# A new order for the opening of a two-block transformer kernel: identity, memory, weights, bias table

**Profiler page.** One profiled execution on the slowest core, in us unless ns is written; L12 is line 12 of the kernel. 1 busy time (PEld: TensorE's weight loads), 2 busy tenths in 40 slices (PEclk: granted clock), 3 DMA queues, 4 the chain that ended last, 5 costly groups with the idle time before them and its releaser, 6 DMA issues.

```text
span 1444.4 us, 22954 instructions
## 1 busy us (share of the span) xinstructions
PE 1416.0 (98%) x9851; PEld 1289.7 (89%) x9851; DVE 900.6 (62%) x1534; ACT 339.6 (24%) x714; POOL 107.5 (7%) x100
## 2 busy tenths in 40 slices
PE   8999999999999999999999999999999999999997
PEld 6886799999888599999988888988889998999986
DVE  2676587675287478867543877723678656766563
ACT  2245212100216221200155214443222102211100
POOL 3100011030100002022000000001000300010110
PEclk9999999999999999999999999999999999999999
DMA  9422457666332167567403333053334444355451
GB/s 316 155 86 94 174 200 270 224 243 233 117 117 89 59 241 266 208 220 255 178 8 111 117 117 117 4 178 129 117 107 152 151 143 149 111 162 161 156 190 39
DMA packets 125013, 222.48 MB, mean 154 GB/s; under 512 B 6105, under 2 KB 33009, under 8 KB 124657
## 3 DMA queue, kind: packets, MB, share of 16 engines
q1 hardware_dynamic: 123178, 218.19, 43.6%
q0 software_dynamic: 1184, 2.56, 0.5%
q10 hardware_dynamic: 551, 0.26, 0.1%
HBM read 218.91 MB, written 2.10 MB: 153 GB/s over the span
## 4 chain that ended last, share of the span: by engine, by line
PE 94%; DVE 4%; DMA 1%; ACT 1%; issue 0%; POOL 0%; DVEq 0%; ACTq 0%
PE acc L1660 62%; PE scr L1660 14%; PE pvw L1660 7%; PE ptb L1660 2%; PE scr L1741 1%; PE pvw L2180 1%; PE ptb L1750 1%; PE scr L2172 1%; PE ptb L2027 1%; PE scr L2150 1%; DMA ring<-in_w_down 1%; PE acc L1692 0%; DVE ring L1057 0%; PE pvw L1760 0%; PE pvw L1766 0%
## 5 line engine op out<-in xcount | busy, mean ns | idle before, releaser
L1660 PE MATMUL acc<-y,ring 128*128 128x256 f32 (+2 forms) x1360 | 250.4, 343 | 3.2 <-ACT y L800 2.4
L1660 PEld LDWEIGHTS acc<-y,ring 128*128 128x128 f32 (+1 forms) x1360 | 216.0, 191 | 28.2 <-issue 5.3
L1660 PE MATMUL acc<-x,ring 128*128 128x128 f32 (+1 forms) x960 | 160.9, 324 | 0.0
L1660 PEld LDWEIGHTS acc<-x,ring 128*128 128x128 f32 x960 | 144.6, 191 | 12.3 <-issue 1.0
L1660 PE MATMUL acc<-hid,ring 128*128 128x128 f32 x736 | 89.6, 276 | 1.3 <-DVE hid L1559 1.3
L1660 PEld LDWEIGHTS acc<-hid,ring 128*128 128x128 f32 x736 | 85.6, 192 | 1.5 <-DVE hid L1559 1.5
L1660 PE MATMUL acc<-ysq,ring 128*128 128x128 f32 (+1 forms) x592 | 84.7, 298 | 0.8 <-ACT ysq L776 0.8
L1660 PE MATMUL acc<-ring,big 128*128 128x512 f32 (+1 forms) x248 | 85.2, 492 | 0.0
L1660 PEld LDWEIGHTS acc<-ysq,ring 128*128 128x128 f32 x592 | 78.3, 192 | 4.4 <-ACT ysq L776 1.2
L1660 PEld LDWEIGHTS acc<-ring,big 128*128 128x128 f32 x248 | 46.4, 190 | 30.0 <-issue 26.7
L1057 DVE SCALAR_TENSOR_TENSOR ring<-ring,silc 128x512 f32<-128x512 f32 x84 | 71.2, 847 | 3.0
(11 more groups left out here) (420 smaller groups left out, 2553.6 us busy)
## 6 DMA issues: line engine op xcount, KB each, us to landing
ring<-in_w_in SPq DMA_DIRECT2D x24, 2048.0 KB, 8.6
ring<-in_w_up SPq DMA_DIRECT2D x16, 2048.0 KB, 7.9
ring<-in_w_down SPq DMA_DIRECT2D x16, 2048.0 KB, 8.0
ring<-in_ada_w SPq DMA_DIRECT2D x12, 2048.0 KB, 13.7
ring<-in_w_ffn_in SPq DMA_DIRECT2D x22, 1024.0 KB, 6.5
ring<-in_w_out SPq DMA_DIRECT2D x6, 2048.0 KB, 7.9
ring<-in_w_o_ssd SPq DMA_DIRECT2D x4, 2048.0 KB, 8.9
ring<-in_w_ffn_out SPq DMA_DIRECT2D x4, 2048.0 KB, 8.4
```

The lines of the kernel that those rows point to most:

```text
L1660: ins = pe.matmul(dst, w, m, start=start, stop=stop, skip_group_check=True)
```

**Timings so far.**

- median of three runs: 1441.73 us (1440.41 to 1445.18)
- profiled execution, its own time: 1446.58 us
- span of its profile: 1444.4 us
- TensorE matmul busy: 1416.0 us (98% of the span)
- VectorE busy: 900.6 us (62%)
- ScalarE busy: 339.6 us (24%)
- chain that ended last, TensorE's share: 94%
- granted TensorE clock, 0 to 100 us: 1.00

**Reference program.**

```python
def relative_bias_offsets(rel_bias, seq):
    offsets = jnp.arange(-(seq - 1), seq, dtype=jnp.int32)
    return rel_bias[t5_bucket(offsets)].T.astype(jnp.float32)
...
x = layer_norm(x, emb_ln_g, emb_ln_b)          # 256 tokens x 1024
mem @ w_mem_kv[l]                              # 256 x 1024 by 1024 x 512: keys (256), values (256)
x @ w_in[l] + b_in[l]                          # 1024 x 2304: conv, queries, keys, values, memory queries
```

**Modification.** The identity is loaded first, on the sync queue. VectorE zeroes the padded convolution buffer first, and TensorE multiplies those zeros five times (128x128 by 128x256) in place of the identity products. The memory's transposes fill four banks, two of them evicted by ScalarE and two by VectorE. Unit 0 arrives in two halves of four chunks; the keys and the first values are formed from chunks 0 to 3, then the bias table is made by one matmul (four rows, not four tables of 128 equal rows), then chunks 4 to 7 follow. The write of the bias table to DRAM broadcasts each row 128 times. Unit 1 is loaded after the small rows. The small product of the second block's bias coefficients moves from the opening into the first layer, behind its first projection unit, and what VectorE makes of it moves behind the convolution.

```diff
--- before.py
+++ after.py
@@ -45,7 +45,7 @@
 GROUPS = UP_UNITS + 2
 STEPS = 12
 DIFF_STEPS = 8
-HEAD_ACCS = 16
+HEAD_ACCS = 12
 
 
 LAYER_ROWS = {"b_in": (0, 18), "conv_b": (18, 2), "conv_ln_g": (20, 2), "conv_ln_b": (22, 2), "b_out": (24, 8),
@@ -286,7 +286,8 @@
         rs0 = sb("rs0", [P, TT])
         xtok = hid[:, 0:8, :].rearrange("p a b -> p (a b)").rearrange("p (t d) -> p t d", t=TT)
         mtok = hid[:, 8:16, :].rearrange("p a b -> p (a b)").rearrange("p (t d) -> p t d", t=TT)
-        offs = hid[:, 16:24, :].rearrange("p a b -> p (a b)").rearrange("p (h j) -> p h j", h=4)
+        offs = hid[0:4, 16:18, :].rearrange("p a b -> p (a b)")
+        blank = upad[:, :, :].rearrange("p a b -> p (a b)")
         strips = nc.dram_tensor("strips", (4 * P * 2 * T + T,), F32).ap()
 
 
@@ -335,6 +336,8 @@
 
 
         ident_in, ones_in = sem("ident_in"), sem("ones_in")
+        mem_half_in, warm_ready, mem_full, mem_copied, coef_full, coef_ready = map(sem, (
+            "mem_half_in", "warm_ready", "mem_full", "mem_copied", "coef_full", "coef_ready"))
         consts_in, x_in, mem_in, small_in, bias_out, bias_in = map(sem, (
             "consts_in", "x_in", "mem_in", "small_in", "bias_out", "bias_in"))
         loaded = [sem(f"loaded{i}") for i in range(RING)]
@@ -404,10 +407,13 @@
                 src = whole[l:l + 1, k0 * P:(k0 + kn) * P, c0:c0 + cn]
                 sp.dma_start(ring[:, s, 0:kn, 0:cn], src.rearrange("o (k p) n -> p (o k) n", p=P)).then_inc(loaded[s], 16)
 
+            sp.dma_start(ident[:, :], a["k_ident"]).then_inc(ident_in, 16)
             sp.dma_start(mtok, a["mem"][0].rearrange("(t p) d -> p t d", p=P)).then_inc(mem_in, 16)
-            layer_unit(0, 0)
+            sp.wait_ge(used, 1)
+            for i, arrived_half in enumerate((mem_half_in, loaded[0])):
+                src = a["w_mem_kv"][0, i * 4 * P:(i + 1) * 4 * P, :]
+                sp.dma_start(ring[:, 0, 4 * i:4 * i + 4, :], src.rearrange("(k p) n -> p k n", p=P)).then_inc(arrived_half, 16)
             sp.dma_start(xtok, a["x"][0].rearrange("(t p) d -> p t d", p=P)).then_inc(x_in, 16)
-            layer_unit(0, 1)
             for name, (r, n) in SHARED_ROWS.items():
                 src = a[name].rearrange("b (r p) -> (b r) p", p=P) if name == "c_2" else a[name].rearrange("(r p) -> r p", p=P)
                 sp.dma_start(prow[r:r + n, 2, :], src).then_inc(small_in, 16)
@@ -417,6 +423,7 @@
                 sp.dma_start(prow[32:33, 4, 64 * j:64 * j + 64], a["kidx_norm_2"].rearrange("(o d) -> o d", o=1))\
                     .then_inc(small_in, 16)
 
+            layer_unit(0, 1)
             layer_unit(0, 2)
             sp.dma_start(lam[:, :, 2:4], a["k_lam"]).then_inc(lam_in, 16)
             for i, name in enumerate(("lambda_q1", "lambda_k1", "lambda_q2", "lambda_k2")):
@@ -462,8 +469,9 @@
                 pool.dma_start(post[:, t:t + 1], positions[:, t * P:(t + 1) * P].rearrange("o p -> p o")).then_inc(pos_in, 16)
 
 
-            pool.wait_ge(drained, ACCS + 4)
-            pool.dma_start(strips[0:4 * P * 2 * T].rearrange("(h p j) -> p h j", p=P, h=4), offs).then_inc(bias_out, 16)
+            pool.wait_ge(drained, ACCS + 3)
+            pool.dma_start(strips[0:4 * P * 2 * T].rearrange("(h p j) -> h p j", p=P, h=4),
+                           offs.unsqueeze(1).broadcast_to([4, P, 2 * T])).then_inc(bias_out, 16)
             pool.wait_ge(bias_out, 16)
             for h in range(4):
                 for t in range(TT):
@@ -522,7 +530,6 @@
             act.sem_inc(o_drained, 1)
             act.sem_inc(ma_free, 2)
 
-            act.dma_start(ident[:, :], a["k_ident"]).then_inc(ident_in, 16)
             act.dma_start(tab1[:, :], a["rel_bias"]).then_inc(consts_in, 16)
             act.dma_start(oneh, a["k_onehot"]).then_inc(consts_in, 16)
             for name, (r, n) in LAYER_ROWS.items():
@@ -542,32 +549,30 @@
 
             act.preload_act_table_set("natural_log_exp_and_others")
 
-            for h in range(4):
-                b = full()
-                act.activation(offs[:, h, :], b[:, :, :], ACT.Copy).then_inc(drained, 1)
-            for j in range(4):
+            for j in (0, 2):
                 b = full()
                 act.activation(memT[:, 2 * j:2 * j + 2, :], b[:, :, :], ACT.Copy).then_inc(drained, 1)
+            b = full()
+            act.activation(offs, b[0:4, :, :].rearrange("p a b -> p (a b)"), ACT.Copy).then_inc(drained, 1)
 
             act.wait_ge(xnorm, 1)
             steps.link(act.activation(rs0[:, :], mv[:, :, 1], ACT.Ln, bias=LN_EPS))
             act.activation(rs0[:, :], rs0[:, :], ACT.Exp, scale=-0.5).then_inc(xnorm_exp, 1)
 
             act.wait_ge(zeroed, 2)
-            b = full()
-            for j, half in enumerate((slice(0, 64), slice(64, 128))):
-                ins = act.activation(kz[half, j, 4:6, :], b[half, :, :], ACT.Copy)
-            ins.then_inc(drained, 1)
+            for i in range(2):
+                b = full()
+                for j, half in enumerate((slice(0, 64), slice(64, 128))):
+                    ins = act.activation(kz[half, j, 4 + i, :], b[half, 0, :], ACT.Copy)
+                ins.then_inc(drained, 1)
 
             b = full()
             act.activation(pcol[:, 0:2, 0:127], b[:, :, 0:127], ACT.Copy).then_inc(drained, 1)
             for i, n in ((2, 123), (3, 128), (4, 33)):
                 b = full()
-                if i == 4:
-                    act.activation(coef[:, :], b[:, 1, 0:HEADS2], ACT.Copy)
                 act.activation(pcol[:, i, 0:n], b[:, 0, 0:n], ACT.Copy).then_inc(drained, 1)
 
-            act.wait_ge(drained, ACCS + 11)
+            act.wait_ge(drained, ACCS + 7)
             for j in range(4):
                 b = full()
                 for i in range(2):
@@ -671,6 +676,9 @@
                 for i in range(2):
                     ins = act.activation(ce[:, i, :], b[:, i, :], ACT.Exp, bias=lcol[:, i:i + 1], scale=-1.0)
                 ins.then_inc(drained, 1)
+                if l == 0:
+                    act.wait_ge(coef_full, 1)
+                    act.activation(coef[:, :], ptb[:, 0, 0:HEADS2], ACT.Copy).then_inc(coef_ready, 1)
 
                 for j in range(2):
                     b = full()
@@ -997,11 +1005,15 @@
             dve.sem_inc(mb_free, 2)
             dve.sem_inc(mc_free, 2)
             dve.sem_inc(mz_free, 1)
+            dve.memset(blank, 0.0).then_inc(warm_ready, 1)
             dve.memset(kz[64:128, 0, :, :], 0.0).then_inc(zeroed, 1)
             dve.memset(kz[0:64, 1, :, :], 0.0).then_inc(zeroed, 1)
-            steps.mark(dve.memset(upad[:, :, :], 0.0))
             dve.memset(sumcol[:, :], 1.0)
             dve.memset(pre[:, :, :, :], 0.0)
+            for m in range(2):
+                dve.wait_ge(mem_full, m + 1)
+                j = 2 * m + 1
+                dve.tensor_copy(memT[:, 2 * j:2 * j + 2, :], scr[m][:, :, :]).then_inc(mem_copied, 1)
 
             dve.wait_ge(x_in, 16)
             for t in range(TT):
@@ -1179,8 +1191,10 @@
             steps.link(tt(lam[:, :, 0], lam[:, :, 0], lam[:, :, 3], ALU.subtract))
             steps.link(ts(lam[:, :, 1], lam[:, :, 0], 1.0, None, ALU.add))
 
-            dve.wait_ge(drained, ACCS + 13)
-            tt(blk[:, :, :], groups[:, :, :], coef[:, :].unsqueeze(1).broadcast_to([P, 4, HEADS2]), ALU.mult).then_inc(blk_ready, 1)
+            def bias_block():
+
+                dve.wait_ge(coef_ready, 1)
+                tt(blk[:, :, :], groups[:, :, :], coef[:, :].unsqueeze(1).broadcast_to([P, 4, HEADS2]), ALU.mult).then_inc(blk_ready, 1)
 
             def bias_steps(ci):
                 if ci >= EARLY_BIAS:
@@ -1205,6 +1219,9 @@
                 dve.wait_ge(drained, done + 4)
                 steps.link(ts(ce, ce, 1.0, None, ALU.add))
                 steps.link(dve.reciprocal(ce, ce))
+                if l == 0:
+                    dve.wait_ge(warm_ready, 1)
+                    dve.wait_ge(coef_ready, 1)
                 steps.link(tt(upad[:, :, PAD:PAD + T], ca, ce, ALU.mult))
 
                 for c in range(2):
@@ -1219,6 +1236,7 @@
                         else:
                             steps.mark(ins)
                 if l == 0:
+                    bias_block()
                     dve.wait_ge(bias_in, 16 * 8)
                 for k in range(STEPS + 1):
                     if k < STEPS:
@@ -1683,28 +1701,47 @@
                 if t:
                     ins.then_inc(filled, 1)
 
+            pe.wait_ge(warm_ready, 1)
+            for _ in range(5):
+                pe.matmul(pvw[:, 0:2, :], blank[:, 0:P], blank[:, 0:T], start=True, stop=True)
             pe.wait_ge(ident_in, 16)
-            for _ in range(8):
-                pe.matmul(pvw[:, 0, :], ident[:, :], ident[:, :], start=True, stop=True)
-            pe.wait_ge(consts_in, 16 * 2)
-            for h in range(4):
-                b = head_bank()
-                pe.matmul(b[:, :, :], tab1[:, h:h + 1].broadcast_to([32, P]), oneh, start=True, stop=True)\
```

(52 more changed lines are left out.)

**After the run.** Slower: a run takes 1.5% more time than it did.

The changed kernel takes 1460.97 us (median; 1458.02 to 1479.17) against 1442.13 us before. The ratio of the mean times is 1.015, 95% interval 1.0108 to 1.0192; the medians give 1.013. It is slower by 19 us, where 11 us less was forecast. The profiled execution took 1458.02 us, its span 1456.2 us.

A forecast was written before the change was run, and what follows sets the result against it. TensorE was taken to bound the kernel. From 6.4 us, terms of 5.2 to 7.7, 0.9, 5.2, 0.9, 1.9 and 3.5 us put the projection 10 to 12.5 us earlier, giving 1431 us, between 1427 and 1436.5.

The forecast's parts named there:

- The opening: TensorE's work before the wide projection, which started at 40.05 us; forecast to end 10 to 12.5 us earlier.
- The sum: Opening on TensorE from 6.4 us: keys and values, bias product, parameter rows, x, last values; projection at 27.4 to 29.9 us.
- The memory's first half of weights: Load in the opening: first half of the memory's unit forecast at 9.8 us, the second at 13 us.
- The step that failed: From opening to end: whatever the opening loses, the end gains, since later transfers and VectorE's steps follow the projection.
- The rival that was named: Unit 1 and row loads come only near 38 us, waits at the convolution cost 2 us: 1442 us; chance of same 0.07.

**Why the prediction was wrong.**

**The main cause.** The bias table is written to DRAM from four neighbouring partitions, 128 copies of each row. That write takes 44.3 us instead of 10.7 us for the same 1 MB, and it holds up the loads that run beside it. The kernel before with this write alone took 1460.75 us, the changed kernel 1460.97 us; the changed kernel with the same table written from 128 partitions took 1435.16 us, under the 1442.86 us of the kernel before that was timed with it.

**The opening was forecast rightly.** The sum said that the wide projection would start at 27.4 to 29.9 us, 10 to 12.5 us earlier; it started at 27.89 us. The memory's first half of weights was there at 10.1 us, where 9.8 us was forecast. After the products of zeros TensorE was no longer slow: the 16 transposes of the memory took 1.94 us (6.89 to 8.83 us) where they took 3.6 us before, and the 16 of x take 1.9 us in both kernels. The granted clock of 1.00 that is given for 0 to 100 us of the kernel before does not speak against this: its trace has no record of the clock until 25.5 us (that of the changed kernel none until 6.7 us), and the view prints 1.00 where there is none. With the slow write alone put right, the changed kernel took 1435.16 us, inside the stated 1427 to 1436.5 us.

**The step that failed.** The prediction took it that what the opening gains, the end gains, because later transfers and VectorE's steps follow the projection. It has no term for the write of the bias table, though the change makes it broadcast four rows. It was the dearest line of the change. The write was issued at 21.3 us and had landed by 65.8 us, and loads that do not follow the projection came late with it: unit 2 landed at 55.8 us (TensorE waited 13.64 us for it), unit 3 at 75.6 us (2.98 us), and the last row of the lambdas at 66.4 us, which held the steps of VectorE that stand ahead of the convolution. The convolution's chain of taps began at 76.3 us instead of 60.0 us.

**What the late loads cost.** In the profile of the changed kernel TensorE waited 18.6 us (13.64 us for unit 2, 2.98 us for unit 3 and 1.94 us behind the convolution), and the 128 records of units 2 and 3 took 33.9 us, where they took 27.9 us with the table written from 128 partitions. That is 24.6 us together; the two profiled spans differ by 23.8 us (1456.2 and 1432.4 us). The start of the convolution goes along with the time (the last two kernels were timed once; each time is set against the kernel before as timed with it, 1442.86 us and for the changed kernel 1442.13 us):

| kernel | write lands after, us | first chained tap, us | against before | time, us | against before |
|---|---|---|---|---|---|
| before | 10.7 | 60.0 | | 1442.86 | |
| before, write from 4 neighbouring partitions | 44.9 | 76.8 | +16.8 | 1460.75 | +18 |
| changed | 44.3 | 76.3 | +16.3 | 1460.97 | +19 |
| changed, write from 128 partitions | 10.2 | 48.4 | -11.6 | 1435.16 | -8 |
| changed, 4 rows eight partitions apart | 18.9 | 51.5 | -8.5 | 1438.33 | -5 |
| changed, four writes, neighbouring partitions | 39.4 | 74.9 | +14.9 | 1463.29 | +20 |

So the change's gain of 12 us in the opening is wholly covered: with the slow write, the kernel with the short opening and the kernel with the long one both end at 1461 us. In both profiles the chain of waits runs through the last lambda row (at 66.4 and 66.7 us) and the convolution to a wait of TensorE at 104 us. But that start is not the only limit. With the four writes TensorE waited 21.77 us for unit 2 and then for nothing until 133 us, so there unit 2 alone sets the time. With the write from 128 partitions, or from rows eight apart, TensorE waited nowhere for more than 0.3 us from the start of the projection to 150 us; an earlier convolution buys nothing there, and the gain is the opening's. The 3 us between these two may be the clock's: it was granted at 0.98 and 0.93 in 700 to 800 us, which is 5 us of a full clock.

**Why that write is slow.** 1 MB in about 39 us is 27 GB/s, and that total hardly depends on how many engines pull at it. With one write the packets of 4096 B took 0.56 to 0.61 us and some four were under way at a time (24 to 26 began in each 4 us): 4 x 4096 B / 0.61 us = 27 GB/s. With four writes of one row each they mostly took 2.27 us on all sixteen: 16 x 4096 B / 2.27 us = 29 GB/s. These four writes landed one after the other, at 35.1, 44.4, 54.0 and 62.6 us, so 256 KB from one partition took about 9.2 us, which is 29 GB/s too: one partition alone is as quick as the four together. With the rows eight partitions apart a packet took 0.159 us. So partitions 0 to 3 share one way out. The Trainium skill says the same on the page SBUF — State Buffer, section "Door 1: The DMA port swizzle": a transfer's bandwidth depends on how many of 16 ports its partitions reach, and partitions 0 to 3 reach one, for which it gives 27.6 GB/s; the runs here agree, with 27 to 29 GB/s.

**Why the loads suffer.** While the write ran, in 32 to 40 us, 49 GB/s moved in all, half of it the write's packets (24.6 GB/s) and half the loads' on the sync queue (24.6 GB/s). In the same stretch with the write taken from 128 partitions 307 GB/s moved, 227 GB/s of it on the sync queue. A reading that fits, and is not shown, is that the loads' packets stand in turn with the write's on the few engines that it uses, so that a load lands only when its share on those engines has. The Trainium skill, page DMA: Bandwidth & Descriptors, section "Queues, rings and completion order", says that each engine goes round its queues packet by packet; the low rate of the loads beside the write agrees, but no run here takes the turns apart.

**The rival that was named** (unit 1 and the row loads out of a saturated memory path, 1442 us) had the right neighbourhood, a load that lands late, and the wrong cause and size: unit 1 was in time in every kernel, and with the write alone put right the new order of the loads cost nothing that the trace shows.

**What stays open.** With the write put right the opening is 11.7 us shorter, the two profiled spans differ by 12.0 us (1444.4 and 1432.4 us, both at a mean granted clock of 0.994), and the medians by 7.7 us (1442.86 and 1435.16 us, interval of the ratio 0.9931 to 0.999). The profiled execution of the kernel before was one of its longer ones (1446.58 us) and that of the other kernel one of its shorter ones (1434.2 us), and no trace of a shorter one of the kernel before shows where the other 4 us lie. The zeros, the evictions by VectorE and the two halves were not run apart from each other.

**What to carry to other kernels.**

Price a transfer by the partitions that it leaves or enters as well as by its bytes: four neighbouring rows repeated 128 times took four times as long as the same megabyte from 128 partitions, and rows eight partitions apart took less than half as long as neighbours. A slow write on a queue of its own is not off the path when loads run beside it; look for the landing that the next stage waits for. A cheap producer (one matmul and one eviction in place of four) can be kept by letting it fill all 128 partitions with repeated rows.

**What the runs showed of the hardware that was not expected.**

More engines on the same source gained little: with four writes from partitions 0 to 3 the transfer engines were 0.96 busy at 48 GB/s, the last of the table landed after 39.4 us instead of 44.3 us, and TensorE waited 21.8 us for unit 2 instead of 13.6 us.

TensorE's granted clock fell to 0.50, its 1.2 GHz level, during the wait for unit 2, and it rose only some time after work had come back: 0.58 in 41.9 to 55.8 us and 0.84 in 55.9 to 72.5 us of the changed kernel, with the engine busy throughout the second stretch (0.50 in 44.3 to 61.2 us, 1.00 in 61.4 to 74.9 us). The 64 records of unit 2 took 16.77 us, against 13.98 us for the 64 of unit 1. The wait of 2.98 us for unit 3 was followed by a second fall (0.50 in 75.1 to 81.7 us), and its 64 records took 17.13 us.

One execution of the kernel before with the slow write took 1480.34 us beside three at 1460.2 to 1461.0 us, and it is the one with a profile. It shows TensorE at 1.2 GHz for 36 us in the second block, busy the whole time:

```profile
762.00:772.00 10.00, 10.00 (x78) 8.02 (x77) 0.00 (x0) 1.57 (x4) 0.00 (x0) 1.00 0.00 0
773.00:809.00 36.00, 36.00 (x167) 35.66 (x166) 6.73 (x7) 12.11 (x14) 0.00 (x0) 0.50 0.18 59
811.00:831.00 20.00, 20.00 (x106) 15.07 (x104) 7.62 (x16) 9.71 (x17) 0.00 (x0) 1.00 0.31 105
```

Ahead of the fall it ran short products (moving operands of 16 columns, 32 records in 3.74 us from 767.84 us). Half of 36 us is 18 us, near the 20 us by which this execution was longer. The other five profiles show a fall at or right behind the same short products too, but a brief one: 0.50 in 756 to 759 us of the kernel before, and some 3 to 7 us at 0.50 in the others. Why the low clock lasted in this one, no trace shows. Two executions of the changed kernel, without profiles, took 1478.83 and 1479.17 us at mean granted clocks of 0.973 and 0.974, where the others had 0.984 to 0.989; 0.977 belongs to the execution of 1480.34 us.
